# One decoder layer on one core: 32-row expert blocks in four column groups, interleaved attention, summed modulation rows and a later first gather

### What does this kernel compute?

```python
mod = silu(c) @ w_ada + b_ada                      # six rows of 1024: sh1 sc1 gt1 sh2 sc2 gt2
u = x * (1 + sc1) + sh1
p = u @ w_in                                       # RWKV columns (shifted) and attention columns
o_rwkv = rwkv7_scan(...)                           # 8 heads of 64
o_dsa = attention over the 128 best earlier tokens of each query, by index scores   # 8 heads
x = LayerNorm(alpha * x + (1 + gt1) * concat(o_rwkv, o_dsa) @ w_out)
u = x * (1 + sc2) + sh2
# MoE: each token goes to 4 of 32 experts
h = (clip(up) + 1) * gate * sigmoid(1.702 * gate)  # gate, up = u @ w_gu[e] + b_gu[e], 2048 columns
y += g * (h @ w_dn[e] + b_dn[e])                   # w_dn 1024 x 1024
x = LayerNorm(alpha * x + (1 + gt2) * y)
```

### What was edited?

- **experts.** Ranks 22 to 30, nine experts that all stand at SMALL places, get blocks of 32 rows: four column groups, each with a quarter of the columns (`gate_quarters`, `down_quarters`), biases laid out in quarters (`bias_quarters`, eight more loads on SP ahead of its wait for the experts' table, f32 instead of f32r), half the hidden values (two turns instead of four), 32 rows gathered, four stores of 32 x 256. The limit from which such an expert takes an extra block falls from 64 to 32 rows.
- **attend.** Tile order 0, 3, 2, 1. Tile 3's rounds lie between the index sums of tiles 2 and 1; the rounds of tiles 2 and 1 lie between the units of tiles 0 and 3, then of 2. The inverse roots are computed once on 64 partitions and spread by matmuls. The index projection is ahead of the q projection, whose steps lie between index scores. The copy L655 goes to ACT, reciprocal and division are done for eight heads at a time. Only eight of the sixteen w_ada pieces are summed here, two in the set-up and six between index scores (4 spreads); the first four are issued in project.
- **prepare** sums the other eight, behind its own matmuls, and loads w_out. **scan** stores the zeros (56 and nine of 32 rows).
- **project.** The first modulation rows are summed as matmuls: bias row, then four 32-row matmuls in four column groups for each piece, a copy, four turns, two DVE copies.
- **route, experts.** The gather of the first rows moves to the start of `experts`; TensorE does the four bias matmuls first, then the turns, into a region of `ps_small`. The w_dn pieces are issued behind the bias loads.

The diff, cut to its core:

```diff
--- before.py
+++ after.py
-HEAVY, FULL, EARLIEST = 3, 10, N_EXP - 1
+HEAVY, FULL, LIGHT, EARLIEST = 3, 10, 22, N_EXP - 1
...
-    SEQUENCE.append((_r, 2 if _part or FULL <= _r < EARLIEST else 4, _part))
+    SEQUENCE.append((_r, 1 if LIGHT <= _r < EARLIEST else 2 if _part or FULL <= _r < EARLIEST else 4, _part))
...
+            pe.wait_ge(c_ready, 2)
+            pe.wait_ge(bias_in, 16)
+            for q in range(4):
+                pe.matmul(ps_part[32 * q:32 * q + 32, :], sh.const("ones")[0:1, 0:32], bias_row[:, q * 512:(q + 1) * 512], start=True, stop=False)
+            for n in range(N_G):
+                pe.wait_ge(ada_in[n % RING], 16 * (n // RING + 1))
+                for k in range(2):
+                    q = 2 * (n % 2) + k
+                    last = pe.matmul(ps_part[32 * q:32 * q + 32, :], sh.c_wide[:, n // 2, :], ada[:, n % RING, k * 512:(k + 1) * 512],
+                                     start=False, stop=(n // 2 == KC - 1))
+                last.then_inc(ada_used, 1)
...
-                if c == 1:
-                    pe.wait_ge(acc_done, 1)
-                    for k in range(2 * KC):
-                        last = pe.matmul(ps_mod[:, k:k + 1], acc0[:, k * P:(k + 1) * P], sh.const("ones")[:, 0:1], start=True, stop=True)
+                if c == 0:
+                    pe.wait_ge(part_taken, 1)
+                    for k in range(4):
+                        last = pe.transpose(ps_mod[:, k * P:(k + 1) * P], mod_part[:, k * P:(k + 1) * P], ident)
                     last.then_inc(mod1_summed, 1)
...
-            v.wait_ge(bias_in, 16)
-            for k in range(N_G):
-                v.wait_ge(ada_in[k % RING], 16 * (k // RING + 1))
-                if k >= 2:
-                    v.wait_ge(ada_used, k - 1)
-                a = acc0[:, (k % 2) * HALF:(k % 2 + 1) * HALF]
-                v.scalar_tensor_tensor(a, ada[:, k % RING, :], c_act[:, k // 2:k // 2 + 1], a, ALU.mult, ALU.add).then_inc(ada_used, 1)
-            v.wait_ge(ada_used, N_G)
-            v.engine_nop().then_inc(acc_done, 1)
...
-                sp.dma_start(ada[:, n % 4, :], io["w_ada"][0, c * P:(c + 1) * P, 2 * D * (g + 1):2 * D * (g + 2)]).then_inc(ada_in[n % 4], 16)
-            sp.wait_ge(ada_used, 2 * KC)
-            sp.dma_start(sh.w_out[:, :, :], io["w_out"][0].rearrange("(c p) n -> p c n", p=P)).then_inc(sh.w_out_in, 16)
-            sp.wait_ge(zeros_ready, 1)
-            for at in UNWRITTEN:
-                sp.dma_start(sh.y_dram[at:at + C, :].rearrange("p (a n) -> p a n", a=2), zeros).then_inc(y_zeroed, 16)
-            sp.wait_ge(y_zeroed, 16 * len(UNWRITTEN))
...
+            def choose(i, r):
+                k = (i + 1) * P
+                if r:
+                    v.wait_ge(replaced[i], r)
+                v.max(best[:, i, :], score[:, i, 0:k]).then_inc(found_max[i], 1)
+                v.wait_ge(found_max[i], r + 1)
+                v.match_replace(score[:, i, 0:k], best[:, i, :], score[:, i, 0:k], TAKEN).then_inc(replaced[i], 1)
...
+            def divide(t):
+                sums = slice(t * HEADS, (t + 1) * HEADS)
+                v.wait_ge(o_done, (t + 1) * HEADS)
+                v.reciprocal(stat[:, 3, sums], stat[:, 2, sums]).then_inc(rsum_ready, 1)
+                v.wait_ge(rsum_ready, t + 1)
+                v.tensor_tensor(sh.cat[:, ORDER[t], D_GROUP:2 * D_GROUP].rearrange("p (h c) -> p h c", c=C),
+                                bank[6 + t % 2][:, :].rearrange("p (h c) -> p h c", c=C),
+                                stat[:, 3, sums].rearrange("p (h a) -> p h a", a=1).broadcast_to([P, HEADS, C]), ALU.mult).then_inc(o_ready, 1)
...
+            for n in range(HEADS):
+                add_index(n)
...
+            for r in range(ROUNDS):
+                choose(3, r)
+                add_index(HEADS + r)
+            make_bias(3)
...
+            for r in range(ROUNDS):
+                choose(2, r)
+                if r >= 2:
+                    logits(r - 2)
+            make_bias(2)
+            for r in range(ROUNDS):
+                choose(1, r)
+                if r < 15 and r % 3 != 2:
+                    logits(14 + r - r // 3)
+            make_bias(1)
+            for u in range(3 * HEADS, 4 * HEADS):
+                logits(u)
+            divide(3)
...
+            for n in range(KC + 4, 2 * KC):
+                sh.load_rows(sp, n)
+            sp.wait_ge(sh.rows_used, 2 * KC)
+            sp.dma_start(sh.w_out[:, :, :], io["w_out"][0].rearrange("(c p) n -> p c n", p=P)).then_inc(sh.w_out_in, 16)
...
+            sp.wait_ge(zeros_ready, 1)
+            for at in UNWRITTEN:
+                sp.dma_start(sh.y_dram[at:at + C, :], zeros[:, :]).then_inc(y_zeroed, 16)
+            for at in UNWRITTEN_HALVES:
+                sp.dma_start(sh.y_dram[at:at + HALF_C, :], zeros[0:HALF_C, :]).then_inc(y_zeroed, 16)
...
-            pool.indirect_dma_start(sh.modb[:, 0:D], None, sh.u2_dram, bass.IndirectOffsetOnAxis(ap=sh.ids_first[:, 0:1], axis=0)).then_inc(sh.xb_in, 16)
...
+            pool.indirect_dma_start(x_b, None, sh.u2_dram, bass.IndirectOffsetOnAxis(ap=sh.ids_first[:, 0:1], axis=0)).then_inc(xb_in, 16)
...
+            for q in range(4):
+                rows = slice(q * N_EXP, (q + 1) * N_EXP)
+                sp.dma_start(bias_q[rows, 0:512], io["b_gu"][0][:, q * 512:(q + 1) * 512]).then_inc(bias_q_in, 16)
+                sp.dma_start(bias_q[rows, 512:768], io["b_dn"][0][:, q * 256:(q + 1) * 256]).then_inc(bias_q_in, 16)
             sp.wait_ge(expert_ready, 2)
...
+            def gate_quarters(ps, xT, n):
+                for q in range(4):
+                    last = pe.matmul(ps[32 * q:32 * q + 32, 0, :], xT[:, n, 0:32], wg[n][:, q * 512:(q + 1) * 512], start=False, stop=(n == NG - 1))
+                return last
...
+            def down_quarters(hT, n, k):
+                at = 4 * k + n
+                for q in range(4):
+                    last = pe.matmul(ps_y[32 * q:32 * q + 32, 0, 0:256], hT[:, at * 32:at * 32 + 32], wd[:, n, k, q * 256:(q + 1) * 256],
+                                     start=False, stop=(n == ND - 1 and k == 1))
...
                 pe.wait_ge(sh.expert_bias_in, 192)
                 for q in range(4):
-                    if q == 2:
-                        pe.wait_ge(xb_ready, 1)
                     pe.matmul(ps_b[:, q, :], sh.const("ones")[0:1, :], sh.bias_raw[0:1, q * 512:(q + 1) * 512], start=True, stop=False)
+                pe.wait_ge(xb_in, 16)
+                for c in range(KC):
+                    last = pe.transpose(xT_first_ps[:, c, :], x_b[:, c * P:(c + 1) * P], ident)
+                last.then_inc(xb_turned, 1)
+                pe.wait_ge(xb_ready, 1)
```

### What does the profiler show before the change?

How to read it: one execution, slowest core, us unless ns; L and a number is a source line. 1 busy time by engine, 2 the same in 40 slices (tenths; PEclk the granted TensorE clock), 3 DMA queues, 4 the chain that set the end, 5 groups by cost and what they waited for, 6 DMA issues and landing times. The chain is left out here.

```text
span 1803.4 us, 22324 instructions
## 1 busy us (share of the span) xinstructions
PE 1602.3 (89%) x9049; PEld 793.4 (44%) x9049; DVE 589.9 (33%) x1206; ACT 252.0 (14%) x477; POOL 125.1 (7%) x115
## 2 busy tenths in 40 slices
PE   2998879528888959999989999999999999999994
PEld 2784227327775534334323334444444444334331
DVE  5224866394445756202111211021021021112114
ACT  1322325413322110000000000000000000000000
POOL 1340000001110000000000000000000000000003
PEclk9998859759978969999999999999999999999998
DMA  8223189300004347998899799999999999998896
GB/s 334 69 67 129 70 342 211 83 35 3 3 3 147 132 163 241 408 413 323 352 412 413 314 397 413 424 415 402 418 377 373 420 375 370 423 406 349 360 386 263
DMA packets 98142, 506.67 MB, mean 281 GB/s; under 512 B 12487, under 2 KB 22388, under 8 KB 46388
## 3 DMA queue, kind: packets, MB, share of 16 engines
q1 hardware_dynamic: 80566, 466.65, 66.2%
q0 software_dynamic: 5808, 20.45, 3.2%
q10 hardware_dynamic: 11664, 18.12, 2.8%
HBM read 472.94 MB, written 32.24 MB: 280 GB/s over the span
## 5 line engine op out<-in xcount | busy, mean ns | idle before, releaser
L1691 PE MATMUL ps_big<-w_gu_raw,xT_big 128*128 128x512 f32 x704 | 310.5, 598 | 0.1
L1696 PE MATMUL ps_small<-w_gu_raw,xT_small 128*64 128x512 f32 x1088 | 242.3, 596 | 3.5 <-DMA w_gu_raw<-w_gu_dram 3.5
L1691 PEld LDWEIGHTS ps_big<-w_gu_raw,xT_big 128*128 128x128 f32 x704 | 132.4, 191 | 164.4 <-issue 162.5
L1702 PE MATMUL ps_y<-w_out_sb,hT_big 128*128 128x512 f32 x352 | 156.3, 597 | 0.0
L1696 PEld LDWEIGHTS ps_small<-w_gu_raw,xT_small 128*64 128x64 f32 x1088 | 74.6, 137 | 149.6 <-issue 138.3
L1709 PE MATMUL ps_y<-w_out_sb,hT_small 128*64 128x512 f32 x544 | 122.4, 602 | 2.3 <-DMA w_out_sb<-w_dn_dram 2.2
L1935 DVE COPY hT_small<-ps_small 128x512 f32<-128x512 f32 x17 | 11.8, 691 | 289.6 <-PE ps_small L1686 289.6
L1696 PE MATMUL ps_big<-w_gu_raw,xT_big 128*64 128x512 f32 x448 | 99.7, 596 | 0.9 <-DMA w_gu_raw<-w_gu_dram 0.9
L1702 PEld LDWEIGHTS ps_y<-w_out_sb,hT_big 128*128 128x128 f32 x352 | 65.1, 190 | 78.0 <-issue 77.7
L1956 DVE TENSOR_SCALAR cat_tm<-ps_small 128x512 f32<-128x512 f32 x17 | 11.8, 692 | 255.9 <-PE ps_small L1696 255.9
L1862 ACT ACTIVATE cat_tm<-cat_tm 128x1024 f32<-128x1024 f32 (+1 forms) x18 | 16.0, 891 | 556.6 <-DVE cat_tm L1943 556.6
(11 more groups left out here) (399 smaller groups left out, 1982.4 us busy)
## 6 DMA issues: line engine op xcount, KB each, us to landing
w_gu_raw<-w_gu_dram SPq DMA_DIRECT2D x256, 1024.0 KB, 12.8
w_out_sb<-w_dn_dram SPq DMA_DIRECT2D x128, 1024.0 KB, 13.4
w_out_sb<-w_ada_dram SPq DMA_DIRECT2D x16, 1024.0 KB, 8.6
y_dram<-cat_tm SPq DMA_DIRECT2D x56, 256.0 KB, 4.8
w_out_sb<-w_ada_dram SPq DMA_DIRECT2D x16, 512.0 KB, 10.5
y_dram<-modb ACTq DMA_DIRECT2D x11, 512.0 KB, 7.8
w_in_sb<-w_in_dram ACTq DMA_DIRECT2D x5, 1024.0 KB, 5.1
y_dram<-y_small ACTq DMA_DIRECT2D x34, 128.0 KB, 7.1
```

Source lines behind the costliest of these rows:

```text
L1691: last = pe.matmul(ps[:, q, :], xT[:, n, :], wg[n][:, q * 512:(q + 1) * 512], start=False, stop=(n == NG - 1))
L1696: last = pe.matmul(ps[HB * (q % 2):HB * (q % 2) + HB, q // 2, :], xT[:, n, 0:HB], wg[n][:, q * 512:(q + 1) * 512], start=False, stop=(n == ...
L1702: last = pe.matmul(ps_y[:, q, :], hT[:, (2 * n + k) * P:(2 * n + k + 1) * P], wd[:, n, k, q * 512:(q + 1) * 512], start=False, stop=(n == ...
```

### How fast was the old version?

| | us |
|---|---|
| median of three runs | 1800.84 (1799.94 to 1807.91) |
| the profiled execution | 1805.17, span 1803.4 |
| project | 0 to 151.8 |
| attend | 152.1 to 333.5 |
| prepare, scan | 333.5 to 392.6, 392.9 to 564.1 |
| route | 565.6 to 667.2 |
| experts | 667.2 to 1763.9 |
| finish | 1764.1 to 1801.3 |

### What did the forecast say?

TensorE and DMA were both taken as near their limits in the expert stage. Terms 4 + 36 + 10.8 - 1 + 5 + 27 = 82 off 1805.17 gave 1723, less 4.3 for the median: 1719 us, range 1692 to 1748.

### What happened to the run time?

New time over old: 0.958, so faster.

The changed kernel takes 1728.08 us (median of four runs, 1722.45 to 1729.78) against 1801.63 of the kernel before on the same chip: a ratio of 0.958, 95% interval 0.9548 to 0.9612, so 73.5 us, some 4%, faster. The forecast was 1719 with a range of 1692 to 1748. The profiled execution has a span of 1727.2 us, 76.2 less than before.

A forecast was written before the change was run, and what follows sets the result against it.

The forecast's parts named there:

- Work saved on TensorE: Expert stage: nine 32-row blocks in four column groups save 10.4 us of TensorE work each, 94 us in all.
- (e): Experts: column groups run two at a time, light blocks keep half blocks' time, the 27 us vanish; 1746 us, chance 0.03.
- What the loads leave: Expert stage: weight loads add 66 us of waits, so of 94 us saved on TensorE 27 remain.
- Start of the experts: Route to experts: first gather behind the boundary while bias matmuls run, first gate matmul at 671.5; saves 5 us (3 to 6).
- Attention: Attention: shorter set-up and rounds interleaved with units save 36 us (20 to 47); moving zero stores to the scan saves 10.8.
- Projection: Project stage: modulation sums become matmuls in column groups that keep up with the loads; saves 4 us (1 to 6).
- Prepare and scan: Prepare and scan: later loads fit, but copies of sums on ScalarE delay DVE; costs 1 us (0 to 4).
- (a): Experts: TensorE's clock falls to half in the new waits for weights, costing 20 us; 1739 us, chance 0.12.
- (b): Attention: gains only 20 of 36 us, as each round waits for the unit between; 1735 us, chance 0.11.
- (c): Experts: weight loads run better, 2.60 us a piece; 1701 us, chance 0.09.
- (d): Experts over 32 rows take extra 61 us blocks: one gives 1780 us, chance 0.03; two give 1841, chance 0.02.
- a ledger by pairs of blocks: Experts: each of 18 pairs takes the longer of TensorE work and loads less queue lead; 74.8 us of waits.

The follow-up runs named there:

- half_again: Changed kernel with ranks 22 to 30 back in 64-row blocks in two column groups; 1754.27 us, ratio 0.9736.
- late_only: Kernel before with only the changed route and expert stages, plus nine more zero stores in attention; 1774.23 us, ratio 0.9842.
- the other order: Changed kernel with another table ORDER, spreading expert pairs that need more loads than TensorE work between the others; 1723.56 us, ratio 0.9556.

### Why was the prediction right, and where it was off?

The time was forecast 9 us too low, well inside the range. Part of that is luck: two steps came out 15 us worse than forecast, and two others 9 us better. By the steps:

1. **Work saved on TensorE, 94:** 88. A light block's gate took 7.3 to 7.4 (7.0), its down part 3.66 (3.5), and the plain f32 biases, for which nothing was taken, 1.12 for the gate and 0.59 for the down part, where the half block had 0.73 and 0.79. The forecast's own parts (7.2, 3.6 and 0.5) add up to 11.3 a block and 102 for nine, not 10.4 and 94; that slip lay toward the measured 88. Rival (e) is out by the lengths of gate and down part.
2. **What the loads leave, 27:** right in kind, small by 6. From the first gate matmul to the end of the last expert the kernel before took 1083.8 us and the changed one 1050.8, 33.0 less; half_again and late_only have 30.6 and 26.3 for the whole stage. The waits fell in the pairs named, within 850 to 930 and 1200 to 1520. TensorE idles 52.7 us of the 1050.8, not 74.8, but the stage's records are also 14.6 us slower than with half the weights (1007.5 against 992.9 busy), at a granted clock of 0.89 and 0.95 in the windows that wait: 67.3 in both forms. Before it idled 10.5 (1083.8 less 1073.3 busy). 88 - (67.3 - 10.5) = 31, where the forecast had 94 - 66 = 27. So two terms were off against each other: the saved work by 6 and the added waits by 9, the latter since a piece took 2.645 to 2.67 us, not 2.67 to 2.70. By the forecast's slope of 9 us for 0.04 the rate is 5.6 of it; 1.9 are the waits of before, put at 8.6.
3. **Start of the experts, 5:** 3.5 (route 7.2 shorter, first gate matmul 3.7 later in the stage), with 4.0 for the move of the gather alone, where the forecast had 5 for both. From the boundary to the first gate matmul it took 12.7 us, not 11: the gather was issued 0.7 behind TensorE's start and took 1.77 on GpSimd, and the landing ended 2.42 after the bias matmuls.
4. **Attention, 36 + 10.8:** 49.9 measured for 46.8. That the sum is right to 3 is in part luck. The set-up and the drain are 1 and 3 longer than put, and the stage's edges shorter. The two loops took 53 as forecast, but with other terms: the records of the rounds sum to 33.7 us where 27.5 were counted, those of the units' steps to 17.8 (records overlap a little) where 20 were, and DVE waits 1.6 us for TensorE and not some 5. And 4.7 of the gain are DVE's longer part in the one profiled execution of the kernel before. The interleaving alone is worth 28 us, which the later expectation put at 17, by the same undersized rounds. The 10.8 of the zero stores are in the stage, but moved alone they did not show in the time (ratio 1.0011), nor did moving them back (1729.37 against 1728.08).
5. **Projection, 4:** 3.9.
6. **Prepare and scan, +1 (0 to 4):** this is the step that failed: +14.6. Prepare was +4.1: between its sums over partitions TensorE ran at half clock, L773's two records took 2.08 us in three of four places, where the kernel before (L716) had 1.12 in three of four, so that DVE's wait for `rk_prod` grew from 7.42 to 10.92. In the scan the queue hid the stores but for some 3.5 us at most; no term stood there for the clock, though the stage is longer by 0.3 to 0.4 us for each us at half clock. Attend in turn had 76.8 us at half clock and now 17.1; the time at half clock from attend to scan fell from 172 to 131 us, but more of it lies in the scan, where it counts. Why it lies there stays open.

Rows of prepare: TensorE in the kernel before, then TensorE and DVE in the kernel after:

```profile
349.43 1.12 PE L716 MATMUL prepare_bank<-kk_squares,consts_sb 128*128 128x512 f32 x2 [1.21 <-ACT kk_squares L741]
```

```profile
295.25 2.08 PE L773 MATMUL prepare_bank<-kk_squares,consts_sb 128*128 128x512 f32 x2 [1.20 <-ACT kk_squares L813]
```

```profile
307.44 0.75 DVE L850 SCALAR_TENSOR_TENSOR rk_prod<-pT,cols 128x512 f32<-128x512 f32 x1 [10.92 <-PE prepare_bank L782]
```

The sum of the terms: -3.9 - 49.9 + 14.6 - 3.5 - 33.0 = -75.7 of the 76.2 that the spans differ. Against the forecast's -82 prepare and scan cost 13.6 and the start 1.4, and the experts and attention gave back 6 and 3.

**The rivals.** (a) The clock falls in the waits: it did, 44.2 us at half clock in the experts against 19.5, but its price was small and not 20 us: the same expert code took 1068.2 us with 44.2 us at half clock and 1070.6 with 57.7 (late_only). The slower records lie in windows with a DMA share of 1.01, so they seem to take up time that would else be a wait; that is argued, not shown by a run. It is the scan, of which the rival did not speak, where the clock cost. The Trainium skill ("TensorE: Matmul & The Clock Gate", "HAM oscillation") tells of short bursts between DMA waits after which the engine starts cold; the window 850 to 930, with clock 0.89 and 15.4 us of idle, agrees in that the clock fell there. (b) Attention gains little: out, by 49.9 us. (c) The loads run better, 2.60 a piece: in part, at 2.645, a third of its 18 us. (d) No extra block appeared: 704 + 448 + 512 + 576 gate records and nothing else. (e) out. The range's upper end, named as (a) with (b), would by their prices be 1755 and not 1748.

Four column groups pass a 512-column f32 record in 0.115 us each, where a full-width record takes 310.8 / 704 = 0.441, so 3.8 times, and a quarter gate takes 7.3 us. The Trainium skill ("TensorE: Matmul & The Clock Gate", "Measured speedup vs the span model") has 2.38 times for three column tiles, from which the prediction estimated 12 us. That is another form; for this one the measurement decides.

### What carries over to other kernels?

When TensorE and the DMA engines are both near full, keep a ledger by pairs of blocks: it named the pairs that wait and told that about a third of the saved work would count. Count a wait removed there only if no load stands behind it (taking away DVE's 4.4 us brought 1.3 in the stage). Price a step in the form in which it will run: a round of three tiles took 2.96 us, but the same three one by one take 1.4, 1.25 and 0.98. And treat a stage that swings between two clock levels as a stage with a spread of its own: the 10.8 us that moving the stores alone takes off attention did not show in the time at all, so measure each such part in several runs.

### What was not expected?

- The scan, unchanged in code but for the stores, lasts 168.5 to 188.2 us over twelve kernels, with 35.3 to 82.3 us at half clock, near a line of slope 0.3 to 0.4. It is the widest spread of any stage whose code stayed the same.
- In the expert stage 13.5 us more at half clock go with 2.4 us more of the stage in the same code (1070.6 against 1068.2), and the other order, with 59.8 us of it, has the shorter stage (1063.3).
- The zero stores (15.9 MB) cost 10.9 us in attend, where they run beside the loads, and in the scan at most some 3.5.
- In attention the interleaved rounds leave DVE busy for 49.1 of 53.0 us in the two loops; one after the other, rounds and units leave first TensorE and then DVE idle, 28 us more.
- 32-row column groups take about a fourth of a full-width record's time each: 0.115 us for a 512-column f32 record at full clock (66.2 us / 576, from the kernel with half the weights), against 0.223 with two groups (242.3 / 1088, in half_again; 115.6 / 512 = 0.226 in the changed kernel) and 0.441 at full width.
